# Hybrid decoder layer on eight cores: second-stage weights cast in DRAM, memory rows and the sample's z gate moved into the DeltaNet stage

### Which function is being tuned?

```python
xn = rmsnorm(x, g_pre_mix)
(hg_q, hg_f, hg_i, hg_gate, gdn_qkv, gdn_z, gdn_a, gdn_b, mem_q, gates) = _split_in(xn @ w_in)
...                                   # HGRN2 recurrence, 4 heads of 128x128
o_gdn, s_gdn_new = gdn_chunked(gq, gk, gv, beta, glog, s_gdn)
o_gdn = rmsnorm(o_gdn, g_gdn_out) * silu(gdn_z)
kv = rmsnorm(mem, g_mem) @ w_mem_kv   # 256 memory rows -> keys, values, both also outputs
s = einsum('bthd,bmhd->bhtm', mq, mem_k) * (MEM_HD ** -0.5)
o_mem = einsum('bhtm,bmhd->bthd', softmax(s), mem_v)
merged = g_hg * (o_hg @ w_br_hg) + g_gdn * (o_gdn @ w_br_gdn) + g_mem * (o_mem @ w_br_mem)
h = x + rmsnorm(merged @ w_out, g_post_mix)
gate, up = split(rmsnorm(h, g_pre_ffn) @ w_ffn_in)
y = h + rmsnorm((silu(gate) * up) @ w_ffn_out, g_post_ffn)
```

### What does the change do?

w_hg, w_mem_kv and w_mq are cast to bf16 copies in DRAM in DeltaNet windows 1 to 4 (24 DMAs), and the FFN casts move to windows 3 to 8, four pairs a window; whg, wkv and wmq are loaded from the copies. wkv gets a place of its own between the memory rows and Z0, so that it can be loaded in the DeltaNet stage once the z projections are done. Memory norm, its transposes and the key/value rows become a stream K of the DeltaNet's list; K^T (`KT`) stays in the second stage. The sample's z projection and gate go from R to the last step of A. Many constants of both orders are new, and the first and last windows get offsets of their own (`ends`).

```diff
-    "K": (-0.2, 3.4, 8.4, 12.4, 16.4),
-    "K_at": -27.0,
+    "K": (-14.0,),
+    "K_at": 0.0,
...
+    "ends": (0.0, 0.0, 0.0, -8.5, 0.0, 0.0, 0.0, -5.2, 0.0, 1.3, 0.9, -7.2, 0.0, 0.0, 0.0, -0.3, 0.0, 0.0, 0.0, 2.4, 0.0, -5.0, 0.0, 0.0),
+    "K": (495.0, 505.0, 544.0, 556.0, 561.0),
...
+        def st_k(_):                                   # TensorE
+            yield
+            for ti in range(2):
+                bank(n_dve, "m", "dst", ti)
+                e.wait_ge(n_dve, "m", "xs", ti)
+                for k in range(8):
+                    m = e.tr(PSB[gbk["m", "dst", ti]][:, k * 128:(k + 1) * 128], mxs[ti][:, k * 128:(k + 1) * 128], ident_bf[:, :])
...
+            for mt in range(2):
+                for i in range(2):
+                    ps = bank(m_act, "kvo", mt, i)
+                    for k in range(8):
+                        e.wait_ge(m_kv, 7)
+                        m = e.mm(ps[:, :], memnT[:, k, mt * 128:(mt + 1) * 128], wkv[:, k, i * 512:(i + 1) * 512], start=(k == 0), stop=(k == 7))
+                    m.then_inc(*m_pe.up("kvo", mt, i))
+                yield
...
-            for k in range(max(3 * j - 3, 0), min(3 * j, 22)):
+            if 1 <= j <= 4:                            # GpSimd
+                for k in (2 * j - 2, 2 * j - 1):
+                    e.dma(w_hg_h[k], w_hg[:, k, :]).then_inc(*c_mix.up("hg", k))
+                    e.dma(w_kv_h[k], w_mem_kv[:, k, :]).then_inc(*c_mix.up("kv", k))
+                    e.dma(w_mq_h[k], w_mq[:, k, :]).then_inc(*c_mix.up("mq", k))
+            for k in range(max(4 * j - 12, 0), min(4 * j - 8, 22)):
...
             if GW[j][4]:
                 e.wait_ge(g_pe, "qs", 8, 1, 1)
                 e.wait_ge(g_dve, "kn", 8)
+                e.wait_ge(c_mix, "mq", 7)
                 for k in range(8):
-                    e.dma(whg[:, k, :], w_hg[:, k, :]).then_inc(*wb_ld[k].up("hgrn"))
+                    e.dma(whg[:, k, :], w_hg_h[k]).then_inc(*wb_ld[k].up("hgrn"))
...
+        def st_k(_):
+            yield
+            yield
+            e.wait_ge(g_pe, "z", 7, 1)
+            e.wait_ge(g_pe, "z", 8, 1)
+            for k in range(8):
+                e.dma(wkv[:, k, :], w_kv_h[k]).then_inc(*m_kv.up(k))
+            yield
...
     def sp_gdn(e):
+        e.wait_ge(g_pe, "c", 8, 5)
+        for ti in range(2):
+            e.dma(mxb[ti][:, :], mem_prompt[128 * ti:128 * ti + 128, :]).then_inc(*m_ld[ti].up(ti))
...
     def gdn_done(e):
+        e.wait_ge(m_act, "kvo", 1, 1)
+        e.wait_ge(m_dve, "Vsb", 1)
```

More of the change, by code:

```diff
@@ L271 @@
     "A8_at": -29.4,
-    "K": (-0.2, 3.4, 8.4, 12.4, 16.4),
-    "K_at": -27.0,
-    "a": (-0.6, 5.5),
+    "K": (-14.0,),
+    "K_at": 0.0,
+    "a": (-0.6, 5.9),
     "a_at": -5.4,
-    "q": (-5.4,),
-    "q_at": -3.0,
-    "G": (0.0, 2.7),
+    "q": (-5.9,),
+    "q_at": -3.5,
+    "G": (-0.0, 2.7),
     "G_at": 2.2,
@@ L289 @@
     "v_pitch": 3.9,
-    "g": (-3.4,),
+    "g": (-2.1,),
     "g_at": 3.6,
-    "ge": (-0.4, 1.6, 5.0, 6.9),
-    "ge_at": 53.7,
-    "h": (0.1,),
+    "ge": (-0.4, 1.6, 5.7, 7.6),
+    "ge_at": 54.1,
+    "h": (-0.1,),
     "h_at": 67.0,
-    "he": (0.0, 2.5, 3.5, 5.0),
+    "he": (2.5, 3.1, 4.5, 6.6),
     "he_at": 122.0,
-    "m": (0.4, 4.8, 6.4, 12.4),
+    "m": (0.4, 4.8, 6.4, 14.8),
     "m_at": 176.0,
-    "ve": (-0.8,),
+    "ve": (-0.2,),
     "ve_at": 220.0,
@@ L305 @@
     "act": {'B': {1: 1.9, 2: 1.4, 4: 0.1, 0: 0.6, 5: 0.1}, 'M': {4: 0.5}, 'k': {1: 1.7}, 'G': {0: 0.2}},
-    "dve": {'A': {3: 0.9}},
+    "dve": {'A': {3: 0.9}, 'G': {1: 0.6}},
     "pool": {'B': {3: 0.7}, 'k': {1: 2.6}},
@@ L312 @@
     "R": (68.1, 74.3, 80.7, 88.8, 97.7, 115.9, 121.6, 126.7),
[L313 to L316, removed]
+    "G": (-63.1, -56.9, -45.7),
+    "A": (-75.0, -68.1, -63.8, -59.4, -54.0, -49.8, -45.6, -43.0, -40.2, -36.1, -29.9, -26.9, -25.7),
+    "P": (-14.3, -12.4, -10.3, 2.8),
+    "B": (-97.5, -82.1),
     "N": (-6.4, -1.6, 3.1, 6.5, 8.5),
-    "N_at": -114.0,
-    "N_pitch": 5.4,
+    "N_at": -124.1,
+    "N_pitch": 5.9,
     "N2_at": -65.2,
     "N2_pitch": 9.1,
-    "C": (-113.2, -105.4, -76.1, -32.8),
+    "ends": (0.0, 0.0, 0.0, -8.5, 0.0, 0.0, 0.0, -5.2, 0.0, 1.3, 0.9, -7.2, 0.0, 0.0, 0.0, -0.3, 0.0, 0.0, 0.0, 2.4, 0.0, -5.0, 0.0, 0.0),
+    "K": (495.0, 505.0, 544.0, 556.0, 561.0),
+    "C": (-113.2, -104.7, -76.1, -29.2),
 }
@@ L377, in build_program @@
     w_ffn_out_h = nc.dram_tensor("w_ffn_out_h", [22, 128, D], BF16, kind="Internal").ap()
+    w_hg_h = nc.dram_tensor("w_hg_h", [8, 128, 2048], BF16, kind="Internal").ap()
+    w_kv_h = nc.dram_tensor("w_kv_h", [8, 128, 1024], BF16, kind="Internal").ap()
+    w_mq_h = nc.dram_tensor("w_mq_h", [8, 128, 512], BF16, kind="Internal").ap()
     y_prompt = dout("y_prompt", [SEQ, D])
@@ L674, in build_program @@
     c_out = sig("ffn_out_cast", 16)
+    c_mix = sig("second_stage_weights_cast", 16)
     g_wz = sig("gdn_z_weights_loaded", 16)
@@ L693, in two @@
         return ps[:, :].rearrange("p (c t) -> p c t", c=2)[:, :, 0:W]
+    GENDS = (0, 1, 7, 8)
     def gdn_order():
@@ L698, in gdn_order @@
             for j in range(len(GW)):
+                at = GTIMES["period"] * j
+                if j in GENDS:
+                    at += GTIMES["ends"][4 * "LRGAPB".index(stream) + GENDS.index(j)]
                 for s, t in enumerate(GTIMES[stream]):
-                    steps.append((GTIMES["period"] * j + t, len(steps), (stream, j, s)))
+                    steps.append((at + t, len(steps), (stream, j, s)))
         for ti in range(NX.ntiles):
@@ L704, in gdn_order @@
                 steps.append((at + t, len(steps), ("N", ti, s)))
-        for s, t in enumerate(GTIMES["C"]):
-            steps.append((t, len(steps), ("C", 0, s)))
+        for stream in "CK":
+            for s, t in enumerate(GTIMES[stream]):
+                steps.append((t, len(steps), (stream, 0, s)))
         return steps
@@ L730, in gdn_bank_end @@
             j = rest[0]
+        elif name == "m":
+            at = ("dve", "K", 1)
+            j = 0
+        elif name == "kvo":
+            at = ("act", "K", 3 + j)
+            j = 0
         elif name in ("T", "P"):
@@ L737, in gdn_bank_end @@
         elif name == "zs":
-            at = ("dve", "R", 1 + rest[0] if j < 8 else 1)
+            at = ("dve", "R", 1 + rest[0]) if j < 8 else ("dve", "A", 12)
         elif name == "S":
@@ L769, in norm_bank, with zproj @@
             return gbk[key]
+        def zproj(j, p):
+            (tok0, W, TT, cs, is_s) = GW[j]
+            ps = bank(g_dve, "zs", j, p)
+            e.wait_ge(g_wz, 3)
+            for hh in range(2):
+                h = 2 * p + hh
+                for k in range(8):
+                    m = e.mm(ps[:, hh * 256:hh * 256 + W], wz[:, k, h * 128:(h + 1) * 128], xnT[:, k, tok0:tok0 + W], start=(k == 0), stop=(k == 7))
+            m.then_inc(*g_pe.up("z", j, p))
         def st_b(j):
@@ L859, in st_a @@
             yield
+            if is_s:
+                zproj(j, 0)
+                zproj(j, 1)
+            yield
[6 more added lines that the diff above has]
+                    m = e.tr(PSB[gbk["m", "dst", ti]][:, k * 128:(k + 1) * 128], mxs[ti][:, k * 128:(k + 1) * 128], ident_bf[:, :])
+                m.then_inc(*n_pe.up("m", "tr", ti))
+            yield
+            yield
+            e.wait_ge(n_dve, "m", "dst", 1)
+            for mt in range(2):
[6 more added lines that the diff above has]
+                yield
         def st_p(j):
@@ L934, in st_r @@
             g = j % 2
[L936 to L943, removed]
             for c in cs:
@@ L966, in st_r @@
                     if c == 0:
-                        zproj(0)
+                        zproj(j, 0)
                     yield
                     if c == 0:
-                        zproj(1)
+                        zproj(j, 1)
                     oT = bank(g_dve, "t1", j, c)
@@ L994, in st_r @@
             yield
-        gdn_all(e, "pe", {"L": st_l, "R": st_r, "G": st_g, "A": st_a, "P": st_p, "B": st_b, "N": pe_norm(e, NX, norm_bank)})
+        gdn_all(e, "pe", {"L": st_l, "R": st_r, "G": st_g, "A": st_a, "P": st_p, "B": st_b, "N": pe_norm(e, NX, norm_bank), "K": st_k})
     def act_gdn(e):
@@ L1098, in st_a @@
             yield
+            if is_s:
+                for p in range(2):
+                    e.wait_ge(g_pe, "z", j, p)
+                    e.act(zsgS[:, 2 * p:2 * p + 2, :], two(PS[gbk["zs", j, p]], W), AF.Tanh, scale=0.5).then_inc(*g_act.up("zt", j, p))
+            yield
+        def st_k(_):
+            e.wait_ge(n_dve, "m", "stat0")
+            for ti in range(2):
+                e.wait_ge(m_ld[ti], ti)
+                e.act(mxs[ti][:, :], mxb[ti][:, :], AF.Square, accum_out=mstat[:, 0, ti:ti + 1]).then_inc(*n_act.up("m", "sq", ti))
+            e.wait_ge(n_act, "m", "sq", 1)
+            e.act(mstat[:, 1, :], mstat[:, 0, :], AF.Ln, scale=1.0 / D, bias=EPS).then_inc(*n_act.up("m", "ln"))
+            e.wait_ge(n_act, "m", "ln")
```

(93 more changed lines are left out.)

### Where does the old version spend its time?

One profiled execution on the slowest core, in us unless ns is written; L12 is line 12 of the kernel. 1 busy time (PEld: TensorE's weight loads), 2 busy tenths in 40 slices (PEclk: granted clock), 3 DMA queues, 4 the chain that ended last, 5 costly groups with the idle time before them and its releaser, 6 DMA issues.

```text
span 1677.9 us, 28141 instructions; the slowest of 8 cores (1665.1 to 1677.9 us)
## 1 busy us (share of the span) xinstructions
PE 1483.0 (88%) x11550; PEld 928.9 (55%) x11550; DVE 821.3 (49%) x1327; ACT 724.5 (43%) x1408; POOL 532.3 (32%) x564
## 2 busy tenths in 40 slices
PE   4668888889848888888879999999999999999996
PEld 3557777778636666676644444445444444444542
DVE  4657677666723777756542222237631432323421
ACT  2665766676743555666642222236311212112221
POOL 4323343434352423221213333347521112112102
PEclk9788999899868987898889999999999999999998
DMA  8463223333196525431481121024561442432311
GB/s 168 110 115 39 45 39 58 58 58 58 30 172 137 157 76 144 97 57 26 76 179 29 32 45 26 7 58 139 192 227 74 147 142 75 151 113 100 130 61 44
DMA packets 43424, 154.89 MB, mean 92 GB/s; under 512 B 6044, under 2 KB 7264, under 8 KB 42208
## 3 DMA queue, kind: packets, MB, share of 16 engines
q0 software_dynamic: 29840, 106.28, 29.2%
q1 hardware_dynamic: 13456, 46.82, 8.3%
HBM read 187.17 MB, written 36.33 MB: 133 GB/s over the span
## 4 chain that ended last, share of the span: by engine, by line
PE 74%; DVE 11%; ACT 9%; DMA 4%; issue 2%; POOL 1%; POOLq 0%; DVEq 0%; ACTq 0%; SPq 0%
PE psum L106 71%; PE psum L111 3%; ACT glnv L116 2%; ACT L116 2%; DMA wkv<-w_mem_kv 1%; DMA xt<-x_prompt 1%; ACT mP L116 1%; DVE hS L121 1%; DVE hth L158 1%; ACT hln L116 1%; DVE gknT L121 1%; DVE gqnT L133 1%; DVE gVb L121 1%; DMA new_gdn_p<-gS 1%; DVE gTn L138 1%
## 5 line engine op out<-in xcount | busy, mean ns | idle before, releaser
L106 PE MATMUL psum<-hnT,wfi 128*128 128x512 bf16 (+1 forms) x1760 | 315.5, 342 | 1.0 <-DVE hnT L121 0.9
L106 PEld LDWEIGHTS psum<-hnT,wfi 128*128 128x128 bf16 x1760 | 147.7, 98 | 167.0 <-issue 1.6
L106 PE MATMUL psum<-xnT,wgate 128*128 128x512 bf16 (+1 forms) x960 | 190.8, 343 | 0.0
L116 ACT ACTIVATE fth<-psum 128x512 f32<-128x512 f32 x110 | 57.5, 523 | 233.2 <-PE psum L106 229.8
L116 ACT ACTIVATE mgth<-psum 128x512 f32<-128x512 f32 (+1 forms) x120 | 62.1, 523 | 196.2 <-DVE mgterm L133 116.5
L133 DVE SCALAR_TENSOR_TENSOR fs<-fth,psum 128x512 f32<-128x512 f32 x110 | 65.4, 594 | 141.3 <-ACT fth L116 140.4
L106 PEld LDWEIGHTS psum<-xnT,wgate 128*128 128x128 bf16 x960 | 82.9, 98 | 92.2 <-issue 1.6
L106 PE MATMUL psum<-wfoa,actT 128*128 128x512 bf16 (+1 forms) x578 | 130.3, 379 | 0.0
L101 POOL DMA_DIRECT2D wfi<-w_ffn_in_h x88 | 47.1, 535 | 230.9 <-PE psum L106 226.7
L106 PE MATMUL psum<-xnT,wqkv 128*128 128x256 bf16 (+1 forms) x864 | 105.7, 281 | 0.9 <-DVE gkhat L121 0.6
L133 DVE SCALAR_TENSOR_TENSOR mgterm<-mgth,psum 128x512 f32<-128x512 f32 (+1 forms) x80 | 47.5, 594 | 110.8 <-PE psum L106 94.5
(11 more groups left out here) (329 smaller groups left out, 2906.5 us busy)
## 6 DMA issues: line engine op xcount, KB each, us to landing
wfi<-w_ffn_in_h POOLq DMA_DIRECT2D x88, 512.0 KB, 3.9
w_ffn_in_h<-w_ffn_in POOLq DMA_DIRECT2D x22, 512.0 KB, 13.5
xt<-x_prompt SPq DMA_DIRECT2D x16, 512.0 KB, 4.9
oxt<-x_prompt SPq DMA_DIRECT2D x16, 512.0 KB, 3.8
y_prompt<-fyt SPq DMA_DIRECT2D x16, 512.0 KB, 2.6
wgate<-w_in_gates POOLq DMA_DIRECT2D x8, 768.0 KB, 6.7
w_ffn_out_h<-w_ffn_out POOLq DMA_DIRECT2D x22, 256.0 KB, 14.7
wfoa<-w_ffn_out_h POOLq DMA_DIRECT2D x17, 256.0 KB, 4.0
```

What stands on the lines that cost most here:

```text
L106: return self.go(self.h.matmul(out, lhsT=lhsT, rhs=rhs, start=start, stop=stop))
L116: return self.go(self.h.activation(out=out, in_=in_, func=func, **kw))
```

### How fast was the old version?

| | before |
|---|---|
| time, median of 3 (lowest to highest) | 1682.13 us (1678.29 to 1908.11) |
| the profiled execution's own time, and its span | 1679.41 us, 1677.9 us |
| TensorE busy, VectorE, ScalarE, GpSimd | 88%, 49%, 43%, 32% |
| chain that ended last, share of TensorE | 74% |
| 450 to 476 us: TensorE busy, DMA share | 20.73 us, 0.41 |
| whg: issued by GpSimd, last matmul that waited for it starts | 463.0 us, 495.4 us |
| whg, wkv, wmq: median from issue to landing | 17.3, 19.8, 24.2 us |
| wkv issued | 485.9 us |
| first prompt window of HGRN starts on TensorE | 527.3 us |
| time for one DMA issue of whg on GpSimd | about 0.54 us |

### What was predicted before the run?

It took TensorE at the hand-over to be bound by loads, not arithmetic. Gains of 29 and 3 us less 10 for the stall and 2 for casts gave 20 us, so 1682 becomes 1662 us, 1648 to 1677 in 8 cases of 10.

### Faster or slower?

About level: a run takes 0.22% more time than it did.

The changed kernel takes 1684.29 us (median of 20 runs; the kernel before 1681.6 us, also of 20). The ratio is 1.0022, 95% interval 1.0013 to 1.0031: slower by 0.2%, where faster by 1.2% was forecast.

A forecast was written before the change was run, and what follows sets the result against it.

The forecast's parts named there:

- The hand-over is bound by loads, and 25.9 us of idle are at stake.: DeltaNet's hand-over to the second stage, 476 to 526 us: TensorE idles 25.9 us for whg (15.0), wkv (5.6), memory rows (5.3).
- 3 us for K^T at full clock: K^T in the second stage: 5.99 us before, should take about 3 us at full clock; 3 us counted as gain.
- The memory norm moves ahead, and its wait goes.: Memory norm and its load move ahead of the hand-over, so TensorE's 5.3 us wait for normalised memory rows goes.
- The sum: Whole forecast at the hand-over: 29 + 3 - 10 - 2 = 20 us gained, so 1682 becomes about 1662 us.
- whg complete by 480 to 486 us, wkv by 488 to 492: Weight loads at the hand-over: halved sources bring whg by 480 to 486 us, wkv, behind it, by about 488 to 492.
- TensorE stalls about 10 us for wkv in the middle of the recurrence.: DeltaNet's end: key/value rows stand ahead of the last recurrence steps in TensorE's list, so it stalls about 10 us.
- then to finish some 6 us of recurrence, after which GpSimd and SyncE may load the sample states: After TensorE's stall at the key/value rows: some 6 us of recurrence remain, then GpSimd and SyncE may load sample states.
- The casts cost about 2 us.: The 24 casts: some 13 us of GpSimd off the path, plus DMA time at queues near 0.36; 2 us allowed.
- The way to the other side: Hand-over: whg and wkv together arrive no sooner, last state's store and followers start near 510; about 1690 us; no separate chance.
- the forecast's own main line: Expected course at the hand-over: wkv about 488 to 492 us, about 10 us stall, some 6 us recurrence; about 1662 us.

### Why was the prediction wrong?

**The main cause.** The change consists of two parts that pull apart. The bf16 copies, alone, take the kernel to a ratio of 0.9931 (about 12 us faster). The rest of the change, the new order at the hand-over above all, gives it all back: with everything in, HGRN's first prompt window starts at 531.1 us instead of 512.7 us, and the ratio is 1.0022. The whole of that difference arises behind the issue of wkv, which comes at 479.8 and 480.8 us: from there to HGRN's start it is 51.3 us instead of 31.9. What costs is what the new order makes wait. The key/value rows must wait for wkv (TensorE idle 11.5 us); they stand ahead of the last recurrence steps; and GpSimd loads the first sample states and wmq only after both. wmq is thus issued at 513.0 us instead of 491.1, and TensorE waits another 8.9 us for it. With the rows behind the recurrence, the convolution rows stored first, and GpSimd's loads no longer behind the key/value rows, the same change takes 1663.08 us (median of four), ratio 0.9882. The last of these edits, two waits of one engine, is worth 10.8 us between wkv's issue and HGRN's start, and about 11 us of time.

Point by point:

- *The hand-over is bound by loads, and 25.9 us of idle are at stake.* Right. The waits for whg and the memory rows did go, 20.3 us.
- *3 us for K^T at full clock.* It fell by 2.3 us, from 5.99 to 3.66, but the gain was handed on: the first 16 matmuls of the key/value rows now stand right behind the stall, where K^T stood before, and took 5.78 us instead of 3.62.
- *The memory norm moves ahead, and its wait goes.* The wait went, but the norm's own work came onto the path: 3.5 us of squares and scaling on ScalarE and VectorE, and 2.4 us more on VectorE, stand in the chain between steps of the triangular solve, and TensorE waited 6.7 us for a tile of that solve, a wait that the kernel before did not have. The sum has no term for it.
- *whg complete by 480 to 486 us, wkv by 488 to 492.* whg about right, partly by luck: the estimate began from an issue at 463 us, but the issue slid to 469.8 us, and the eight loads then took 10.6 us in the median instead of 17.3, so that the last had landed by 487 us. wkv was there at 493.0 us, 1 us late.
- *TensorE stalls about 10 us for wkv in the middle of the recurrence.* Right (11.5 us; 8.5 us on another core). The step that failed is the next one: "then to finish some 6 us of recurrence, after which GpSimd and SyncE may load the sample states" was said, and given no price. In the kernel before, these loads ran in the shadow of whg and wkv; moved behind them, wmq (12.2 us from its last issue to landing) came into the open, for 8.9 us. A stall in a list was priced by the idle time of its own engine, and the transfers that it holds back were left out.
- *The store of the sample's convolution rows.* Not in the sum at all. The change loads 1 MB of memory rows ahead of this 384 KB store, and more FFN casts run beside it; it took 13.0 us instead of 2.4, and ScalarE, which must not overwrite those rows, stood 8.9 us for it, TensorE 8.4 us behind it. With the store first and the memory norm later in the list, the kernel was about 0.3% faster than the changed one; the two were not tried apart. The Trainium skill, page "DMA: Bandwidth & Descriptors", section "Issuing engines are not separate DMA queues", says that DMAs begun from several engines share the same DMA engines; this case's numbers agree: with the bf16 copies alone, which add casts issued by GpSimd around this store of SyncE's and nothing on its own queue, it took four times as long (9.5 us; 6.1 to 10.3 us over the eight cores, 2.3 to 3.7 before).
- *The casts cost about 2 us.* Wrong in sign. In the early windows the new schedule of casts gains: a load of x, issued at about 96 us, took 22.5 us behind three pairs of FFN casts and 13.9 us behind the smaller casts that now stand there (18.2 to 22.5 and 12.3 to 15.3 us over the eight cores). By the z gate of prompt window 5 the kernel with the copies alone is 4.7 us ahead of the one before and the changed kernel 5.1 us, as means of eight cores.
- *The way to the other side: the weights arrive no sooner, and everything behind the recurrence's end starts only near 510 us, then 1690 us.* Half of it happened. wkv was there 19 us sooner than before (493.0 against 512.3 us), but the first sample state was loaded at 511.9 us, and wmq after it. That this needed late weights was the error: by the forecast's own main line, with wkv at 488 to 492 us, some 7 us of key/value rows and 6 us of recurrence, these loads start at 501 us at the earliest (an estimate), where the kernel before issued them at 490.1. The delay stood in no term.

The mechanism of the last edit has its rule in the Trainium skill, page "DMA: Bandwidth & Descriptors", section "Anatomy of one DMA — SWDGE (gpsimd) path": waits on semaphores are held by the issuing engine ahead of the dispatch, and the DMA engines just consume their queues. The trace agrees: in the changed kernel the DMA share was 0.06 from 500 to 512 us, while GpSimd, waiting, issued wmq only at 513.0 us.

What stays open: with all three edits TensorE still waits 5.1 us for wkv, 4.4 us for the sample's norm and 4.4 us for squares (`gsq`) that ScalarE computes behind the memory norm. The edit of GpSimd's two waits was not tried alone on the changed kernel, and the many other constants of the two orders were not tried one by one.

### What carries over to other kernels?

When a step moves ahead across a stage's border, price two things besides its own wait: what stands behind it in each engine's list, and which loads the border's common wait now holds back. A wait added to a shared "stage is done" function binds every engine that calls it; ask of each whether it needs it, since a load held back for nothing came here to about 11 us. Work moved ahead has a place in a list there too: ask what it pushes back. And before a transfer is put ahead of another on a busy machine, look for who waits for the second one: a small store guarded a buffer that the critical engine was about to overwrite.

### What did the runs show of the hardware?

- Halving the source bytes of eight queued loads (8 MB of f32 to 4 MB of bf16, the same 512 KB per load in the on-chip memory) brought the median from issue to landing from 17.3 to 9.7 us with the copies alone, and wmq's from 24.2 to 14.7 us. In the kernel with all three edits, where the memory rows had been loaded more than 40 us earlier and SyncE's loads of sample states came 9 us later, the same wmq loads took 4.5 us.
- A 384 KB store took 2.4 us in the kernel before, 9.5 us with the copies alone, 8.5 us put first in the changed kernel and 13.0 us behind 1 MB of loads there.
- Behind a stall TensorE ran at the lower of its two clock levels. In the changed kernel it had stood idle for 11.5 us; the granted clock was then 0.50 (1.2 GHz) from 493 to 496 us and 1.00 (2.4 GHz) from 499.3 to 502.9 us. The same 16 matmuls of the key/value rows took 5.78 us from 493.0 us on and 3.62 us from 499.3 us on. So 2 us of that stall's cost are not in the row of the wait.
